# Ring units of a streaming-encoder kernel loaded in four partition-interleaved requests, at most four under way

**Profiler page.** One profiled execution on the slowest core, in us unless ns is written; L12 is line 12 of the kernel. 1 busy time (PEld: TensorE's weight loads), 2 busy tenths in 40 slices (PEclk: granted clock), 3 DMA queues, 4 the chain that ended last, 5 costly groups with the idle time before them and its releaser, 6 DMA issues.

```text
span 553.6 us, 13245 instructions; the slowest of 8 cores (542.5 to 553.6 us)
## 1 busy us (share of the span) xinstructions
PE 533.2 (96%) x5585; PEld 482.3 (87%) x5585; DVE 381.1 (69%) x694; ACT 214.3 (39%) x433; POOL 42.1 (8%) x54
## 2 busy tenths in 40 slices
PE   6999999999999999999999999999998998889897
PEld 5887899999999999999999998877787788889897
DVE  3859997979899797979899797794599722222200
ACT  4925554445455444445455443632221520001000
POOL 0010000000000000000000000343045510000000
PEclk8999999999999999999999999999999999788888
DMA  7522533343322234343322314978499989666663
GB/s 241 186 73 78 157 115 115 115 115 107 121 72 59 103 113 115 115 114 112 115 72 61 101 40 130 291 273 259 143 311 331 345 317 317 216 230 231 229 221 112
DMA packets 19723, 90.92 MB, mean 164 GB/s; under 512 B 2896, under 2 KB 3792, under 8 KB 13648
## 3 DMA queue, kind: packets, MB, share of 16 engines
q1 hardware_dynamic: 19376, 89.99, 50.8%
q10 hardware_dynamic: 288, 0.09, 0.1%
HBM read 89.44 MB, written 0.62 MB: 163 GB/s over the span
## 4 chain that ended last, share of the span: by engine, by line
PE 85%; DVE 6%; issue 3%; DMA 2%; ACT 2%; SPq 1%; POOL 0%; ACTq 0%; POOLq 0%
PE ps L971 16%; PE ps L693 11%; PE ps L695 11%; PE ps L694 11%; PE ps L634 9%; PE ps L635 9%; PE ps L636 9%; PE ps L737 4%; DMA x<-xt 1%; DMA raw_dn<-dn 1%; DVE wl L1241 1%; PE ps L903 1%; DVE xl L1245 1%; DVE rp L1465 1%; DVE terms_l L1460 1%
## 5 line engine op out<-in xcount | busy, mean ns | idle before, releaser
L693 PE MATMUL ps<-xt_h,wh 128*128 128x256 f32 x288 | 81.5, 283 | 1.0 <-ACT snap L1023 1.0
L695 PE MATMUL ps<-xt_h,wl 128*128 128x256 f32 x288 | 81.5, 283 | 0.0
L694 PE MATMUL ps<-xt_l,wh 128*128 128x256 f32 x288 | 81.5, 283 | 0.0
L634 PE MATMUL ps<-hid,wh 128*128 128x512 f32 x176 | 68.9, 392 | 0.0
L635 PE MATMUL ps<-hid,wh 128*128 128x512 f32 x176 | 68.9, 391 | 0.0
L636 PE MATMUL ps<-hid,wl 128*128 128x512 f32 x176 | 68.5, 389 | 0.0
L693 PE MATMUL ps<-xh,wh 128*128 128x256 f32 x216 | 61.3, 284 | 0.8 <-DVE wl L1241 0.8
L695 PE MATMUL ps<-xh,wl 128*128 128x256 f32 x216 | 61.1, 283 | 0.0
L694 PE MATMUL ps<-xl,wh 128*128 128x256 f32 x216 | 61.1, 283 | 0.0
L693 PEld LDWEIGHTS ps<-xt_h,wh 128*128 128x128 f32 x288 | 55.1, 191 | 2.6 <-issue 1.3
L694 PEld LDWEIGHTS ps<-xt_l,wh 128*128 128x128 f32 x288 | 55.1, 191 | 1.3
(11 more groups left out here) (230 smaller groups left out, 978.5 us busy)
## 6 DMA issues: line engine op xcount, KB each, us to landing
raw<-gu SPq DMA_DIRECT2D x44, 512.0 KB, 5.1
ring<-gu SPq DMA_DIRECT2D x18, 1024.0 KB, 11.4
raw_dn<-dn SPq DMA_DIRECT2D x22, 512.0 KB, 6.1
ring<-dn SPq DMA_DIRECT2D x9, 1024.0 KB, 6.0
ring<-win SPq DMA_DIRECT2D x7, 1024.0 KB, 13.4
ring<-wout SPq DMA_DIRECT2D x4, 1024.0 KB, 15.2
x<-xt SPq DMA_DIRECT2D x4, 512.0 KB, 10.0
ring_x<-win SPq DMA_DIRECT2D x2, 1024.0 KB, 12.6
```

Source lines behind the costliest of these rows:

```text
L634: pe.matmul(out, ah, bh, start=first, stop=False)
L693: pe.matmul(out, ah, bh, start=fresh, stop=False, skip_group_check=True)
L694: pe.matmul(out, ah, bl, start=False, stop=False, skip_group_check=True)
L695: mm = pe.matmul(out, al, bh, start=False, stop=last, skip_group_check=True)
```

**Starting point.**

| | us |
|---|---|
| median of 3 runs | 553.63 (552.85 to 554.12) |
| span of the profiled execution, slowest core (6) | 553.6 |
| spans of the eight cores | 542.5 to 553.6 |
| granted clock, die 0 / die 1 (medians) | 0.994 / 0.975 |
| TensorE matmul busy | 533.2 (96%) |
| VectorE busy | 381.1 (69%) |
| ScalarE busy | 214.3 (39%) |
| hardware DMA queue, share of 16 engines | 50.8% |
| HBM read | 89.44 MB |

**Computes.**

```python
x = x + 0.5 * swiglu(rmsnorm(x, ffn1_norm), ffn1_w_gate, ffn1_w_up, ffn1_w_down)   # 1024 -> 2816 -> 1024
h = rmsnorm(x, mix_norm)
z = h @ w_in                                    # 1024 -> 2888: gb, gc, xv, q, k, v, qi, ki, wi
u = gc * xv                                     # gated convolution of width 3
conv_out = gb * sum(up[:, j:j + T] * conv_w[j] for j in range(3))
q, k = rope(rmsnorm(q)), rope(rmsnorm(k))       # 8 heads, 2 key heads, 64 wide
# token indexer: score = sum_h relu(qi . ki) * wi; top_k keys; softmax attention over them
x = x + concat([conv_out, attn], -1) @ w_out
x = x + 0.5 * swiglu(rmsnorm(x, ffn2_norm), ffn2_w_gate, ffn2_w_up, ffn2_w_down)
return x, k, v, ki, conv_state
```

**Modification.** Every ring unit is now loaded by four requests. Request q takes partitions q, q+4, q+8 and so on, 32 of them (256 KB). There are four semaphores, one for each q, instead of one for each slot, and before SyncE issues request q of unit r it waits until request q of unit r-1 has landed. So at most four ring requests are under way. TensorE's wait for a unit becomes four waits. Slots, order, bytes and the waits on `ring_used` stay.

```diff
+QUARTERS = 4
...
-        ring_in = [sem(f"ring_in{s}") for s in range(SLOTS)]
+        ring_in = [sem(f"ring_in{q}") for q in range(QUARTERS)]
...
+        def quarter_wait(eng, r, q):
+            eng.wait_ge(ring_in[q], 16 * (r + 1))
+
         def ring_wait(eng, r):
-            eng.wait_ge(ring_in[r % SLOTS], 16 * (r // SLOTS + 1))
+            for q in range(QUARTERS):
+                quarter_wait(eng, r, q)
...
-                sp.dma_start(slot_of(r), src).then_inc(ring_in[r % SLOTS], 16)
+                for q in range(QUARTERS):
+
+                    if r:
+                        quarter_wait(sp, r - 1, q)
+                    sp.dma_start(slot_of(r)[q:P:QUARTERS, :], src[q:P:QUARTERS, :]).then_inc(ring_in[q], 16)
```

**Estimate beforehand.** TensorE was taken to set the time from 343 us to the end. Minus 1.5 us for fetches, minus 1 us for the clock, plus 1 us for waits gave about 552.3 us, 546.5 to 557 us in 8 of 10 cases.

**Effect.** Slower: a run takes 3.9% more time than it did.

The changed kernel took 575.33 us (median of 4 runs, 574.16 to 576.45); the kernel before took 553.88 us beside it. The ratio is 1.0387, with a 95% interval of 1.0351 to 1.0422: 21 us slower, outside the predicted range. Some executions further down, of the kernel before too, took 577 to 608 us with the cores of one die at a lower clock; the ratios leave them out. The profiled execution took 574.16 us, with a span of 572.4 us on its slowest core (7) and 565.4 to 572.4 us over the eight.

What follows compares the result with a forecast made beforehand.

Steps and rivals of the forecast that it cites:

- the cost of a unit under the cap: Ring loads from 394 us on: 3.1 to 3.6 us a unit, so units 9 to 46 end at 512 to 531 us.
- the turnaround: Ring loads, from one landing to the next request's transfer: included in 3.1 to 3.6 us a unit, transfer alone 3.1 us.
- strongest way to slower: Ring loads: over 4 us a unit, never catching up, last landing late, about 559 us; slower by over 0.2% had chance 0.27.
- bytes, matmuls and the three added waits: Ring units: bytes and matmuls stay; three more TensorE waits for each of 47 units cost 0 to 2 us in all.
- three terms of its sum: Whole kernel: minus 1.5 us for instruction fetches, minus 1 us for the clock, plus 1 us for waits.
- "issue" pieces: TensorE idle pieces read as instruction fetches, 1.26 and 2.47 us at DMA share near 1.0; gain 1 to 2 us.
- the chance of the clock: Granted clock after the longest idle piece: a shorter piece might spare core 6 up to 8 us; counted as minus 1 us.

**Why the prediction was wrong.**

**The main cause.** The prediction said 552.3 us, with 546.5 to 557 us in 8 of 10 cases; the changed kernel took 575.33 us beside 553.88 us. The cap of four requests leaves too little under way. With four of 256 KB a unit of 1 MB costs 4.54 us (38 units in 172.4 us), against 2.65 us or less on TensorE. The loads no longer build up a lead from 394 us on; the lead is used up at 489 us, and TensorE then waits 26.1 us on ring loads (25.6 to 28.8 us over the cores). The loads would have to come at 4.03 us each ((547 - 394) / 38), or 260 GB/s, to be in time; 38 times the missing 0.51 us is 19 us, nearly all of the loss (an estimate). Taking the cap away and keeping the four requests gave 548.4 us where the kernel before took 551.67; a cap of eight requests gave 549.63 there; a cap of four requests of 1 MB gave 554.66 beside 554.17. These three have over 320 GB/s from 412 to 432 us, the changed kernel 228. With the cap of the changed kernel on the last 18 units only, it took 555.84 us beside 554.17: a lead that has been built covers most of what the late units lack. Bytes under way divided by the median time to landing is about what the cap lets through, and where the cap binds the measured rate is near it:

| under way at most | us to landing | quotient, GB/s | measured, 412 to 432 us | time, us |
|---|---|---|---|---|
| one of 1 MB | 5.0 | 210 | 210 | 626.2 (one run) |
| four of 256 KB, adjacent partitions | 4.8 | 218 | 218 | 595.57 |
| four of 256 KB, every fourth partition | 4.4 | 238 | 228 | 575.33 |
| eight of 256 KB, every fourth partition | 6.0 | 350 | 322 | 549.63 |
| four of 1 MB | 10.2 | 411 | 335 | 554.66 |

In the last two rows the DMA share of that stretch is 1.00: the DMA engines are busy all the time, and the cap no longer limits the rate.

**The failed step: the cost of a unit under the cap.** The prediction took 3.1 us for the transfer of a unit and up to 3.6 us "with the turnaround", the time from one landing to the next request's transfer, and so had the last unit in place at 512 to 531 us, well before it was wanted at 547. The measured 4.54 us put it at 566 us. It priced the turnaround at 0 to 0.5 us, though one of its own rows had 1 MB landing in 6.0 us, twice the transfer. Each of the four requests holds its place from issue until its landing is seen, so a place is free again only after the whole landing, 4.4 us, and the DMA engines stand idle for a fifth of the time (share 0.76 to 0.81). It also took the 334 GB/s of a deep queue for a shallow one.

**Its strongest way to slower was this one**, "a unit cost over 4 us, the loads never catch up", and it came true. Its price of 559 us was too low as well: 394 us plus 38 units of 4.54 us is 566.5 us, and the last unit's matmuls and the output follow. With 0.4 us a unit between the upper bound of 3.6 us and this case, the range should have been wider and the chance of slower larger than 0.27.

**Right: bytes, matmuls and the three added waits.** The three added waits of TensorE for each unit were put at 0 to 2 us. From 455 to 475 us, with four waits a unit, TensorE was busy for 20.00 of 20.00 us on core 7, and eight requests under way with four waits took 549.63 us against 548.4 us with no cap and one wait. SyncE took 0.47 us for an issue under the cap and not the 0.33 us that the prediction had, which alone costs nothing here: without a cap it took 0.58 us, and the loads were in time. (The three terms of its sum, 1.5 us less than 553.63, give 552.1 and not 552.3 us, which changes nothing.)

**Right in kind, too small in size: the "issue" pieces.** These are pieces of TensorE's idle time in which it waited for nothing that the profile shows. The prediction read them as instruction fetches behind queued loads and counted a gain of 1 to 2 us. Between 454 and 489 us TensorE's "issue" idle time in the second FFN was 3.4 to 7.1 us a core before (mean 4.7) and 0 to 2.0 us (mean 0.6) under the cap. With eight quarter requests under way it was 3.8 to 6.2 us again; with the cap on the last 18 units only, 0 to 2.1 us. So with at most 1 MB under way these pieces are shorter, by about 4 us a core in that stretch. From 454 us to the end they fell from 6.8 to 13.2 us a core (mean 10.1) to 0 to 2.0 us (mean 0.6); some of the late ones may be hidden in the waits on loads. Waits of 27.0 us on ring loads (mean of the cores) less this 9.5 us make 17.5 of the 21.6 us by which the cores' spans grew; what the other 4 us are isn't shown. That the pieces are fetches is still an inference, from their place: in the kernel before they stand about 127 matmul records, or a multiple of it, apart.

**Not borne out: the chance of the clock.** The prediction gave 1 us for a drop of the granted clock after a long idle piece, which a shorter piece might spare. In the kernel with the cap on the last 18 units only, cores 0 to 3 fell to 0.81 in the ten microseconds after 454 us and stayed there until 530 us. On core 0 TensorE had been busy without a break when it fell (columns: us, PE, PEld, DVE, ACT and POOL busy with counts, granted clock, DMA share, GB/s):

```profile
452.00:454.00 2.00, 2.00 (x55) 1.84 (x53) 1.40 (x3) 0.47 (x1) 0.00 (x0) 1.00 0.85 254
454.00:456.00 2.00, 2.00 (x58) 2.00 (x56) 0.64 (x3) 0.00 (x0) 0.00 (x0) 0.86 0.79 246
456.00:458.00 2.00, 2.00 (x43) 1.89 (x38) 0.00 (x0) 0.00 (x0) 0.00 (x0) 0.81 1.05 303
```

In the kernel before, core 0 had "issue" pieces of up to 2.2 us and kept 1.00. So this fall needs no long idle piece, and a long one doesn't always bring it. The same kernel before, on the chip where it took 551.67 us, had mean clocks of 0.98 to 1.00 on its cores in its 17 executions under 555 us; on the chip where it took 554.17 us several cores had 0.96 in most of them. For this kernel the drop went with the chip. In the first pair of traces the kernel before had cores 6 and 7 at 0.81 from 489 us on and the changed one no core below 1.00 from 454 to 489 us; whether the change did that isn't shown. Once starved, the changed kernel's core 7 had 0.84 (495 to 515 us), and some units took 3.7 to 4.1 us instead of 2.44.

**Open:** why four uncapped requests a unit are 0.6% faster than one of 1 MB. No run here separates it.

**What to carry to other kernels.**

Before limiting loads in flight, divide the bytes that may be under way by the time to landing in the profile, not by the link's rate, and compare the quotient with what the consumer takes; in the stretch from 412 to 432 us 1 MB under way gave 210 to 228 GB/s here, 2 MB gave 322, and many MB 334. Count the whole time from issue to landing for each request of a capped queue. A shortfall in the stretch where the lead is built shows up only much later, when the lead is gone (here 95 us later), so look at the DMA rate of that stretch and not only at the waits. When a load is split over partitions, interleave them: adjacent quarters took 595.6 us where interleaved ones took 575.3.

**What the runs showed of the hardware.**

- 32 adjacent partitions a request kept the DMA engines busy for 0.97 of the time at 219 GB/s; every fourth partition gave 227 to 251 GB/s at 0.76 to 0.81.
- A 1 MB request with no other ring load under way landed in 5.0 us, about 1.9 us more than its transfer at the full rate.
- SyncE needed 0.33 us to issue a whole unit; for an interleaved quarter 0.47 us under the cap and 0.58 us without it (medians), so 1.9 to 2.3 us a unit. Without the cap the loads still came at 328 GB/s, so that was no limit.
- At no more than 1 MB under way TensorE's "issue" pieces nearly vanished (from 4.7 to 0.6 us a core from 454 to 489 us, means); at 2 MB under way they were back (3.8 to 6.2 us).
- With the cap on the last 18 units only, the granted clock of core 0 fell from 1.00 to 0.81 between 454 and 458 us, while TensorE was busy without a break, and stayed there until 530 us.
